# Asking for a layer's first expert weights only when all rows are normalised

## The chip, the cores and the metric

One core of a Trainium2 chip runs the whole program. The metric is device time in microseconds, the median of several executions; one further execution was profiled. PE is TensorE, DVE is VectorE, ACT is ScalarE, POOL is GpSimd and SP is SyncE, which here does nothing but wait and issue transfers. SP, ACT and POOL each have their own transfer queue, and all of them end on the same 16 DMA engines; in the profile q1 is SP's queue, q0 POOL's and q10 ACT's.

## The reference, cut to what matters

Two layers work on 1024 tokens of 1024 features, all in float32. Each layer has a mixer (a gated unit with a short convolution in layer 0, a Conformer convolution in layer 1) and then a grouped mixture of experts. The part around the change is this:

```python
for l in range(DEPTH):
    ...
    x = x + g1[:, None, :] * y                      # end of the mixer
    h = modulate(rms_norm(x, norm_ffn_g[l]), sh2, sc2)
    x = x + g2[:, None, :] * grouped_moe(h, router_w, router_bias, moe_w_gate[l],
                                         moe_w_up[l], moe_w_down[l])

def grouped_moe(h, ...):
    scores = sigmoid(t @ router_w)                  # 16 experts in 4 groups
    ...                                             # best group, then its top 2 experts
    a = silu(t @ w_gate[e]) * (t @ w_up[e])         # 1024 -> 256, for each expert e
    y = (a * gates) @ w_down[e]                     # 256 -> 1024
```

## The kernel before, in words

The mixer ends with an output projection (`project_in`, `x_pieces`, `project`), four pairs of 128-row blocks after one another. While it runs, finished rows of x are stored to memory (L938, on ACT's queue), squared for the norm, and multiplied into the router's logits. As its last matmul ends, the routing begins: ACT makes the last roots and the sigmoid, then writes the normalised rows of blocks 4 to 7 (L960; each counts one on the semaphore `xn_ok`); blocks 0 to 3 were normalised by DVE earlier (L1630). POOL waits for each block on `xn_ok` and stores it to `xn_scratch` in memory (L710), 512 KB a block. Meanwhile DVE's `route` chooses experts, makes a place for each token in tiles of 128 places (two units of 64, each of one expert), and from these the token ids (`TOKI`, L1777).

POOL then waits until all eight stores have landed, does a one-element add that marks this wait (L731, `met`), waits for the ids, copies those of the first tile (L771) and gathers the tile's 128 rows of 4 KB from `xn_scratch` (L719, semaphore `xg_in`). Later tiles are gathered in quarter rows (L725). TensorE transposes the first tile (L1336), ACT evicts it (L874), and the first gate/up product (L1385, `first_gate_up`) runs after waiting for expert 0's gate and up weights; `first_down` (L1398) waits for its down weights. TensorE fills the time before with matmuls that keep it warm (L1292). Then come the tile loops.

The expert weights go through four buffers, 3 MB each: gate and up 1 MB each (L514, L515), down 1 MB (L522). SP issues them in a fixed order, and an issue waits until its buffer is free:

- expert 1 of the layer, during the mixer, before `experts`;
- then a wait for the last projection matmul (`full`) and others long met, which frees buffer 0;
- `experts`: expert 0 into buffer 0; a wait for the gathered first tile (`xg_in`); expert 2; waits for x's pieces, the normalised rows and x's stores, which free buffer 3 (it lies on x); expert 3; and then experts 4 to 15 as the loops empty the buffers.

ACT also asks, as routing starts, for the gate rows of the layer (`gate_rows`, L822, 512 KB written from one row to all partitions), and in layer 1 for the final norm's row (L863, the same size).

Of the kernel before, what the change touches and what calls it, by code (L numbers as in the profile page):

```python
# [137 lines left out]
def trunk(nc, i, out):  # L138
    with ExitStack() as ctx:
# [3 lines left out]
        def sem(name):  # L143
            return ctx.enter_context(nc.semaphore(name))
# [194 lines left out]
        xn_ok = sem("xn_ready")  # L339
# [153 lines left out]
        def _(sp):  # L493
# [15 lines left out]
            def gate_up_weights(l, n):  # L509

                e, b = EG * (n % EG) + n // EG, n % NEB
                g = i["moe_w_gate"][l, e].rearrange("(p k) f -> p k f", p=P)
                u = i["moe_w_up"][l, e].rearrange("(p k) f -> p k f", p=P)
                sp.dma_start(WXP[:, 3 * b, :, :], g).then_inc(up_in[b], 16)  # L514
                sp.dma_start(WXP[:, 3 * b + 1, :, :], u).then_inc(up_in[b], 16)  # L515

            def down_weights(l, n):

                e, b = EG * (n % EG) + n // EG, n % NEB
                at = b * EXP  # L520
                wd = WX[:, at + 2 * KC * FE:at + EXP].rearrange("p (k n) -> p k n", k=2)
                sp.dma_start(wd, i["moe_w_down"][l, e].rearrange("(k p) n -> p k n", p=P)  # L522
                             ).then_inc(down_in[b], 16)

            def expert(l, n):
                gate_up_weights(l, n)
                down_weights(l, n)

            def experts(l):
                expert(l, 0)  # L530
                sp.wait_ge(xg_in, 16 * (l + 1))
                expert(l, 2)

                sp.wait_ge(xtr2, 16 * (l + 1))
                sp.wait_ge(xn_ok, 8 * (2 * l + 2))
                sp.wait_ge(x_out, 64 * (l + 1))
                expert(l, NEB - 1)
                sp.wait_ge(tab_ok, l + 1)

                def last_tile_of(n):  # L540

                    return sp.value_load(RT[0:1, n + 1:n + 2], min_val=1, max_val=MAXT)
                before = None
                for n in range(NEB, NE):
                    done = last_tile_of(n - NEB)
                    sp.wait_ge(gu[l], done)
                    gate_up_weights(l, n)
                    if before is not None:
                        sp.wait_ge(dn[l], before)
                        down_weights(l, n - 1)  # L550
                    before = done
                sp.wait_ge(dn[l], before)
                down_weights(l, NE - 1)
                return sp.value_load(RT[0:1, 0:1], min_val=1, max_val=MOST)
# [14 lines left out]
            def reload(l, nt, b):  # L569
# [3 lines left out]
                sp.dma_start(X[:, b, :], xs_dram[P * b:P * b + P, :]).then_inc(x_back[b], 16)  # L573

            nt = experts(0)

            def weights1(n):
# [43 lines left out]
            sp.wait_ge(full, USED1[-1])  # L621
            sp.wait_ge(free["D"], emptied(GROUPS["w1"] + 31))
            nt = experts(1)
            for b in range(NB):
                reload(1, nt, b)
# [1492 lines left out]
```

## Time and profile before

| | |
|---|---|
| median of 3 runs | 1511.41 us (1510.54 to 1511.88) |
| the profiled execution's own time | 1509.8 us |
| its span, first to last instruction | 1508.0 us |
| mean granted TensorE clock | 0.972 |
| busy: PE, DVE, ACT, POOL | 1389.9, 872.7, 481.7, 392.6 us |
| moved by all queues | 293.04 MB, mean 194 GB/s |

The span is shorter than the execution's own time by 1.8 us, which lie before the first and behind the last instruction. Busy times are sums over the span and overlap each other. All times of single instructions are counted from the start of the span. Layer 0's routing lies at about 503 to 540 us, layer 1's at about 1205 to 1243 us.

### The profile page before, as it was taken

To read this page: it belongs to the slowest core of one execution; us is meant where nothing else is said; L and a number is where in the kernel's file an instruction comes from. 1 tells how busy PE (TensorE), PEld (TensorE's weight loads), DVE (VectorE), ACT (ScalarE), POOL (GpSimd) and SP (SyncE) were. 2 spreads that over 40 slices of the span, in tenths; PEclk is the share of its full clock that TensorE was granted. 3 is DMA by queue.
4 is the path that set the end of the run, shared out by engine and by line. 5 is a ranking of instruction groups with operands and counts; after the bars stand their busy time and mean duration, and the time that the engine had idled before them with its cause. 6 is when DMAs were issued, how large, how long until landed. Compare 5 with 4: busy or idle time off the path is not lost.

```text
span 1508.0 us, 18627 instructions
## 1 busy us (share of the span) xinstructions
PE 1389.9 (92%) x5781; PEld 698.5 (46%) x5782; DVE 872.7 (58%) x1476; ACT 481.7 (32%) x763; POOL 392.6 (26%) x590
## 2 busy tenths in 40 slices
PE   5996999999999899999989999999799989998991
PEld 3772543444888533333334433334568843332330
DVE  2447088675342555554537898999953375444553
ACT  3210000000021266666643000011152146665673
POOL 2110000010000166666610000032100036665750
PEclk9998999999999899999999999999999989999995
DMA  9816316764433498999767455546321289999737
GB/s 333 261 61 194 112 42 206 238 198 139 140 140 85 181 324 296 289 316 298 205 189 199 129 155 135 144 109 155 92 94 47 86 316 342 301 367 312 219 77 251
DMA packets 148709, 293.04 MB, mean 194 GB/s; under 512 B 17413, under 2 KB 101473, under 8 KB 140464
## 3 DMA queue, kind: packets, MB, share of 16 engines
q1 hardware_dynamic: 121696, 222.71, 43.9%
q0 software_dynamic: 18736, 55.98, 14.7%
q10 hardware_dynamic: 8224, 13.67, 2.6%
q8 instruction: 32, 0.52, 0.2%
q14 instruction: 21, 0.17, 0.0%
HBM read 243.86 MB, written 48.40 MB: 194 GB/s over the span
## 4 chain that ended last, share of the span: by engine, by line
PE 71%; DVE 16%; DMA 7%; issue 2%; ACT 2%; POOL 1%; DVEq 0%; SPq 0%; ACTq 0%; POOLq 0%
PE bank L1192 20%; PE bank L1275 18%; PE bank L1354 16%; PE bank L1374 7%; DVE R L2042 5%; DMA xsum_scratch<-R,TSUM 3%; DVE WX L1588 3%; PE bank L1484 2%; DVE R L1565 2%; PE bank L1213 1%; DMA R<-xn_scratch,TCUR 1%; PE bank L1142 1%; DMA xsum_scratch<-R,TCUR 1%; PE bank L1155 1%; PE bank L1363 1%
## 5 line engine op out<-in xcount | busy, mean ns | idle before, releaser
L1192 PE MATMUL bank<-HTR,WX 128*128 128x512 f32 x1024 | 451.5, 597 | 0.0
L1192 PEld LDWEIGHTS bank<-HTR,WX 128*128 128x128 f32 x1024 | 192.1, 191 | 239.2 <-issue 238.9
L1354 PE MATMUL bank<-WX,R 128*64 x640 | 283.2, 595 | 4.9 <-ACT R L868 4.9
L1356 PE MATMUL bank<-R 128*64 128x512 f32 x640 | 283.2, 595 | 0.0
L1275 PE MATMUL bank<-WX,R 128*128 128x256 f32 x1024 | 229.2, 383 | 9.3 <-DMA WX<-in_conf_w 7.1
L2042 DVE SCALAR_TENSOR_TENSOR R<-R,PT 128x512 f32<-128x512 f32 (+18 forms) x288 | 231.3, 803 | 10.2
L1275 PEld LDWEIGHTS bank<-WX,R 128*128 128x128 f32 x1024 | 193.4, 191 | 39.4 <-DMA WX<-in_conf_w 7.5
L725 POOL DMA_INDIRECT R<-xn_scratch,TCUR x168 | 188.0, 1119 | 42.9 <-issue 36.4
L1354 PEld LDWEIGHTS bank<-WX,R 128*64 128x64 f32 x640 | 84.4, 137 | 171.5 <-issue 171.5
L1374 PE MATMUL bank<-WX,R 128*64 x320 | 145.7, 598 | 7.3 <-ACT R L890 5.1
L1376 PE MATMUL bank<-R 128*64 128x512 f32 x320 | 145.8, 599 | 0.0
L1588 DVE SCALAR_TENSOR_TENSOR WX<-WX,CAB 128x256 f32<-128x256 f32 x280 | 135.8, 485 | 10.0
L868 ACT ACTIVATE R<-R,MCT 128x128 f32<-128x128 f32 x336 | 133.5, 481 | 15.9 <-DVE R L1826 15.8
L1826 DVE STREAM_TRANSPOSE R<-R 128x512 f32<-128x512 f32 x84 | 92.1, 1106 | 74.8 <-DMA R<-xn_scratch,TCUR 74.5
L1565 DVE TENSOR_TENSOR R<-bank,R 128x256 f32<-128x256 f32 (+1 forms) x66 | 33.9, 514 | 157.5 <-PE bank L1275 80.5
L694 POOL DMA_DIRECT2D gate_scratch<-WX x16 | 7.8, 489 | 367.0 <-DVE WX L1565 367.0
L883 ACT ACTIVATE R<-WX 128x2048 f32 x42 | 80.2, 1910 | 69.6 <-PE bank L1356 53.2
L1374 PEld LDWEIGHTS bank<-WX,R 128*64 128x64 f32 x320 | 43.8, 138 | 99.6 <-issue 99.6
L928 ACT ACTIVATE HTR<-bank 128x512 f32<-128x512 f32 x32 | 18.9, 595 | 212.8 <-PE bank L1213 212.8
L1356 PEld LDWEIGHTS bank<-R 128*64 128x64 f32 x640 | 84.4, 137 | 0.0
L1844 DVE COPY R<-WX 128x2048 f32 x42 | 53.1, 1265 | 53.3 <-issue 51.9
L890 ACT ACTIVATE R<-WX 128x2048 f32 x40 | 76.3, 1907 | 14.6 <-PE bank L1363 13.6
(246 smaller groups left out, 1286.1 us busy)
## 6 DMA issues: line engine op xcount, KB each, us to landing
WX<-in_ada_w SPq DMA_DIRECT2D x48, 1024.0 KB, 11.7
WX<-in_moe_w_gate SPq DMA_DIRECT2D x32, 1024.0 KB, 7.8
WX<-in_moe_w_up SPq DMA_DIRECT2D x32, 1024.0 KB, 10.5
WX<-in_moe_w_down SPq DMA_DIRECT2D x32, 1024.0 KB, 14.0
WX<-in_conf_w SPq DMA_DIRECT2D x20, 1024.0 KB, 9.9
WX<-glu_scratch SPq DMA_DIRECT2D x64, 260.0 KB, 4.8
WX<-in_hyb_w_in SPq DMA_DIRECT2D x10, 1024.0 KB, 11.8
xsum_scratch<-WX ACTq DMA_DIRECT2D x8, 1024.0 KB, 5.5
```

Of the source, the lines that this page charges most:

```text
L725: pool.indirect_dma_start(out=XG[:, FE * c:FE * c + FE], out_offset=None, in_=xn4_dram, in_offset=bass.IndirectOffsetOnAxis(ap=TCUR4[:, c: ...
L868: ins = act.activation(XT[:, k, :], of(k), ACT.Identity, bias=MCT[:, l, 1, k:k + 1], scale=MCT[:, l, 0, k:k + 1])
L883: act.activation(STILL[:, :, 0:KC // 2, :], WXP[:, bass.ds(b * 3, 2), 0:KC // 2, :], ACT.Copy).then_inc(near_ok[l], 1)
L1192: ins = pe.matmul(dst[:], lhs(k), rhs(k), start=(k == 0), stop=(k == kc - 1))
L1275: ins = pe.matmul(dst[:, QW * b:QW * b + QW], src[:, k, t0:t0 + P], w[:, k, :], start=(k == 0), stop=(k == KC - 1))
L1354: pe.matmul(hid[lane[0]], XT[:, k, lane[0]], WXP[:, bass.ds(at, 2), k, :], start=(k == 0), stop=(k == KC - 1))
L1356: ins = pe.matmul(hid[lane[1]], XT[:, k, lane[1]], STILL[:, :, k, :], start=(k == 0), stop=(k == KC - 1))
L1374: pe.matmul(M[1 + h][lane[0], :], AT[:, k, lane[0]], WX[:, bass.ds(at + (2 * KC * FE + c), HT)], start=(k == 0), stop=(k == 1))
L1376: ins = pe.matmul(M[1 + h][lane[1], :], AT[:, k, lane[1]], STILLD[:, c:c + HT], start=(k == 0), stop=(k == 1))
L1588: ins = dve.scalar_tensor_tensor(out=acc, in0=w[:, k, :], scalar=CAB[:, k, 0:1], in1=acc, op0=ALU.mult, op1=ALU.add)
L1826: dve.transpose(XTQ.rearrange("p (k c t) -> p k c t", k=KC, c=SH)[:, :, 2 * h:2 * h + 2, :], XG.rearrange("p (c q k) -> p k c q", c=SH, k= ...
L2042: link(dve.scalar_tensor_tensor(out=o[:, t0:HT], in0=p[:, HT * h + t0 - d:HT * h + HT - d], scalar=tap(CTAPS - 1 - d), in1=o[:, t0:HT], op ...
```

## The change

One wait is added ahead of the requests for expert 0's weights. SP now waits there until all eight blocks of normalised rows of this layer are written. `xn_ok` counts eight for each norm of the program; `8 * (2 * l + 2)` is the count at which the second norm of layer l is complete. The same wait stands already ahead of expert 3.

```diff
             def experts(l):
+                sp.wait_ge(xn_ok, 8 * (2 * l + 2))
                 expert(l, 0)
                 sp.wait_ge(xg_in, 16 * (l + 1))
                 expert(l, 2)
```

## Rows read from the trace of the kernel before

**Rows 1.** The page: shares of the chain that ended last, by engine.

```profile
PE 71%; DVE 16%; DMA 7%; issue 2%; ACT 2%; POOL 1%; DVEq 0%; SPq 0%; ACTq 0%; POOLq 0%
```

**Rows 2.** Timeline of SP: start us, length us, line, operation, tiles.

```profile
503.13 0.33 SPq L514 DMA_DIRECT2D WX<-in_moe_w_gate  x1
...
531.09 0.33 SPq L514 DMA_DIRECT2D WX<-in_moe_w_gate  x1
...
1205.34 0.33 SPq L514 DMA_DIRECT2D WX<-in_moe_w_gate  x1
```

**Rows 3.** Waits of SP, 500 to 550 us: total us, times, longest us.

```profile
SPq L514 <- DMA R<-xn_scratch,TCUR: 26.7, 1, 26.7
```

**Rows 4.** Timeline of ACT: the normalised blocks 4 to 7, layers 0 and 1.

```profile
510.19 4.25 ACT L960 ACTIVATE R<-WX,RSTD 128x1024 f32<-128x1024 f32 x4
...
1213.14 3.21 ACT L960 ACTIVATE R<-WX,RSTD 128x1024 f32<-128x1024 f32 x3
```

**Rows 5.** Timelines and chain: token ids, first gate/up product, a quarter gather's transfer.

```profile
525.48 0.24 DVE L1777 TENSOR_SCALAR TOKI<-R,SPARE 128x25 uint32<-128x25 f32 x1
...
533.25 6.68 DMA R<-xn_scratch,TCUR
...
533.36 7.10 PE L1385 MATMUL bank<-WX,R 128*128 128x512 f32 x16 [0.70 <-ACT R L874]
...
1227.41 0.24 DVE L1777 TENSOR_SCALAR TOKI<-R,SPARE 128x25 uint32<-128x25 f32 x1
...
1235.80 7.11 PE L1385 MATMUL bank<-WX,R 128*128 128x512 f32 x16 [0.70 <-ACT R L874]
```

**Rows 6.** Timeline of POOL: first store, the add behind all stores, first gather.

```profile
511.61 0.53 POOL L710 DMA_DIRECT2D xn_scratch<-R  x1 [34.83 <-ACT R L960]
...
522.86 0.24 POOL L731 TENSOR_TENSOR PSCR<-PSCR 1x1 f32<-1x1 f32 x1 [6.38 <-DMA xn_scratch<-R]
...
526.27 1.57 POOL L719 DMA_INDIRECT R<-xn_scratch,TCUR  x1 [0.28 <-POOL TCUR L771]
...
1227.48 0.21 POOL L731 TENSOR_TENSOR PSCR<-PSCR 1x1 f32<-1x1 f32 x1 [9.09 <-DMA xn_scratch<-R]
...
1228.31 1.41 POOL L719 DMA_INDIRECT R<-xn_scratch,TCUR  x1 [0.40 <-POOL TCUR L771]
```

**Rows 7.** Windows: busy us of engines, last the clock, DMA share and GB/s.

```profile
503.10:514.50 11.40, 9.31 (x39) 4.81 (x38) 6.95 (x30) 10.38 (x19) 1.59 (x3) 0.72 0.89 322
514.50:522.10 7.60, 6.07 (x23) 2.34 (x21) 7.01 (x27) 0.00 (x0) 1.15 (x2) 0.97 1.01 413
522.10:528.50 6.40, 5.14 (x25) 3.71 (x26) 4.94 (x23) 0.00 (x0) 2.04 (x4) 0.74 0.00 1
...
1212.00:1214.00 2.00, 2.00 (x3) 0.67 (x2) 1.61 (x8) 2.00 (x3) 0.48 (x1) 0.50 0.94 279
...
1216.40:1225.80 9.40, 6.30 (x28) 2.99 (x28) 8.80 (x36) 0.00 (x0) 1.15 (x2) 0.95 1.01 411
1225.80:1230.20 4.40, 3.59 (x17) 3.00 (x18) 2.92 (x14) 0.00 (x0) 1.82 (x3) 0.50 0.02 7
```

**Rows 8.** Queues (packets, MB): 503 to 522.2, 1205 to 1226, 504 to 508.5, 511.5 to 515.5.

```profile
q1 hardware_dynamic: 560, 3.15, 46.0%
q0 software_dynamic: 573, 2.09, 26.6%
q10 hardware_dynamic: 416, 1.57, 20.0%
...
q10 hardware_dynamic: 560, 2.10, 24.5%
...
q1 hardware_dynamic: 208, 1.57, 94.5%
...
q10 hardware_dynamic: 205, 0.83, 50.5%
q1 hardware_dynamic: 203, 0.83, 50.4%
```

## The prediction

> **What bounds the kernel now.** I read the page's chain first, then followed it through the two places the change touches: the end of each mixer's output projection, where routing begins. The chain lies on TensorE for 71% of the span, on VectorE for 16%, on transfers for 7% [rows 1]. A transfer counts only where it is in that 7% or where moving it puts it there.
>
> SP's timeline shows where the new wait goes. In layer 0 SP requests the first expert's gate weights at 503.13 us, as the last projection matmul ends, and up and down behind them; in layer 1 at 1205.34 [rows 2]. Its next request, expert 2, is at 531.09 [rows 2], and SP's waits say that it then stood 26.7 us for the first gathered tile [rows 3]. So SP is idle around the edited line, and nothing behind it in its queue could run sooner.
>
> Then the reader of those weights. The first gate/up matmul starts at 533.36 in layer 0, held by ScalarE's eviction and not by a transfer, and at 1235.80 in layer 1 [rows 5]. The weights were asked for 30 us ahead.
>
> The chain between is VectorE's routing: token ids end at 525.72 (525.48 + 0.24) and 1227.65 (1227.41 + 0.24) [rows 5]. GpSimd needs those ids, and all normalised rows stored to memory, before it gathers. Its timeline shows both conditions: the small add that waits for the stores runs at 522.86 and 1227.48, the first gather at 526.27 and 1228.31 [rows 6]. So the stores have 2.6 us to spare in layer 0 (525.72 less 523.10, the add's end) and none in layer 1, where the add ends at 1227.69, 0.04 us after the ids.
>
> Last, the transfers. The engines are full, 413 and 411 GB/s, until 522.1 and 1225.8, then still (1 and 7 GB/s) until the first gather's bytes flow at 528.5 and 1230.2 [rows 7]. That is a hole of 6.4 and 4.4 us. The change moves 3 MB towards it.
>
> **The change, part by part.** *The wait itself.* It opens when ScalarE has written the last normalised block: 510.19 + 4.25 = 514.44, and 1213.14 + 3.21 = 1216.35 [rows 4]. The request moves by 11.3 us in layer 0 (514.44 less 503.13) and 11.0 us in layer 1. One wait instruction per layer on SP, which idles anyway: 0.
>
> *The three requests that move.* Their SP time, some 1.2 us, falls into the 26.7 us wait. In before the stretch 503.1 to 514.5 is busy for a 0.89 share [rows 7], so bytes start about 1.3 us after the request (0.11 of 11.4 us). After the change they start near 515.7 and 1217.6.
>
> *When do they land?* In layer 0 SP's queue moves 3.15 MB (the weights), GpSimd's 2.09 MB (the four stores), ScalarE's 1.57 MB (1 MB of x and 0.5 MB of gate rows) [rows 8]. With the weights out of the way ScalarE's part is gone by about 513. The stores, requested from 511.61 [rows 6], then have some 2.8 us before the weights' first bytes (1.3 us of start taken off). At 410 GB/s that is 1.1 MB, less what is left of the gate rows; I take 0.8 MB gone, with 0 and 1.1 as ends. What remains is 3.15 + 2.09 - 0.8 = 4.4 MB; at 413 GB/s 10.7 us, so the last byte is in at 526.4. That is 2.1 us ahead of the gather's first byte (528.5). With nothing of the stores gone it is 5.24 MB, 12.7 us, 528.4: just clear. In layer 1 ScalarE's queue has 2.10 MB [rows 8], the final norm's row of 0.5 MB being added, so the stores get a little less; I take 0.7 MB gone, 4.55 MB at 411 GB/s, 11.1 us, 1228.7, which is 1.5 us before 1230.2. With nothing gone, 1230.4: 0.2 us over. If the rate were only the 322 GB/s of the first stretch [rows 7], the ends would be 529.4 and 1231.7, 0.9 and 1.5 us over. An overrun delays a 0.5 MB gather by at most its own length, as the bytes ahead of it are all that is left. So the cost lies between 0 and 2.4 us for both layers; I take 0, because the rate was over 410 in both later stretches, which are the ones most like it.
>
> *The first gate/up matmul.* Even at 1231.7 the weights are 4.1 us ahead of 1235.80; in layer 0 they are 3.9 to 7 us ahead. The down weights are wanted a whole gate/up later. Cost 0. If that cover were gone, each microsecond late would be one on the path. The Trainium skill, "DMA: Bandwidth & Descriptors", section "Rules for kernel authors", speaks against the edit: issue a transfer early and wait on its semaphore late. By that rule giving up 11 us of lead would be a loss; by the rows above the lead that is left still covers it, and the sum would be 0 by both unless the landing slipped by more than 4 us.
>
> *The stores of the normalised rows.* They now run partly ahead of the weights and partly beside them. Both ends: if they go wholly first, they finish near 519 and 1221 (all that is asked for ahead of them included, at 410 GB/s), and GpSimd's add is early; then the gather in layer 1 follows the ids at once, as in layer 0. There it came 0.55 us after the ids (526.27 less 525.72), in layer 1 0.66 us; the gain is 0.1 us, in layer 0 nothing. If the weights went wholly first, the stores would finish last, at 526.4 and 1228.7, against ids at 525.72 and 1227.65: about 0.7 and 1.1 us lost. Between: from 511.5 to 515.5, with x's store and the down weights both queued, ScalarE's and SP's queues each moved 0.83 MB in equal numbers of packets [rows 8]. Gate and up go in packets of 7.5 KB (1.57 MB in 208), the down weights in 4.1 KB (0.83 MB in 203) [rows 8]; the stores' 2.09 MB in 573 are 3.6 KB. With equal turns the stores would get about a third beside gate and up: 1.05 MB during gate and up (7.7 us), the rest at half; in layer 1 1.4 MB then ends at about 1227, as before. I take 0 in layer 0 and -0.1 us in layer 1, nearer the early end, since the stores are queued 3 us ahead of the weights. The skill's same page, section "Queues, rings and completion order", says that each engine takes turns between the queues that have work, a packet at a time. The equal counts agree; by that rule alone layer 1 would gain nothing, and the sum would be 0 instead of -0.1.
>
> *What else lies in the stretch.* x's store, the gate rows and the final norm's row leave earlier; their readers come after the gather. VectorE's, TensorE's and ScalarE's work between 503 and 531 waits for none of the moved bytes: 0. Expert 2's request hangs on the first gather, which stays put.
>
> *Sum:* 0 - 0.1 = -0.1 us on the profiled execution's 1509.8 us, so 1509.7. The median of the runs, 1511.41, is 1.6 us above that execution; the forecast for a median is 1511.41 - 0.1, 1511.3. About 0.2%, 3.0 us, is what a measurement of this kernel can tell from no change.
>
> **The rivals.** *A: no change worth measuring* (forecast), as summed.
>
> *B: the weights run into the first gather* (slower). In the window 1212 to 1214, with broadcast rows in the mix, the engines gave only 279 GB/s [rows 7]. At that rate 4.4 MB take 15.8 us, to 531.5, and 4.55 MB 16.3 us, to 1233.9: 3.0 and 3.7 us over. The first gather then lands that much later, and the quarter gathers, whose 6.68 us transfer is on the chain in layer 0 [rows 5], stand behind it on GpSimd's queue. Price 6.7 us, 1518.1. It decides from a sum of 3.0 us, that is from about 295 GB/s. For it: layer 1's margin is only 1.5 us. Against: 410 GB/s in the comparable stretches; and a late first gather also holds back expert 2's weights, with which the quarter gathers now compete, so part would come back.
>
> *C: the stores were holding the gather* (faster). The add in layer 1 has no slack to the ids, so an execution in which the stores land later pays for it. If the 1.6 us between the profiled execution and the median were wholly that, the change would give 1.6 us, 1509.8: still under 0.2%. To exceed it, the stores would have to be 3.0 us behind the ids in ordinary executions, where this trace has 0.04 us. Price at that point 3.1 us (the 0.1 of the sum with it), 1508.3.
>
> *D: the weights go first* (the stores starve): +1.8 us (0.7 + 1.1), 1513.2; within 0.2%.
>
> *E: the wait changes nothing because it is already met.* Excluded: the last block is written 11 us after the request in both layers.
>
> **Chances and range.** A 0.76, D 0.09, B 0.09, C beyond 0.2% 0.06. Faster by over 0.2% is that part of C, 0.06; slower is B, 0.10 with a remainder of D; the rest, 0.84, is within. The range takes in A with the spread of the runs (1510.54 to 1511.88), C's 1.6 us and D with the 2.4 us of overrun: 1509.3 to 1514.0.
>
> **What would show it.** Right: gate requested near 514.5 and 1216.4; SP's queue idle from 503 to 515; the transfer engines still again by about 526.5 and 1228.7; the first gather at 526.2 to 526.3 and 1228.2 to 1228.3 after its ids, taking as long as now; the first gate/up still released by ScalarE. Wrong: GpSimd's add after the ids (D), transfers with no gap before the gather and a later first tile (B), the first gate/up matmul waiting for a weight transfer, or a difference in the expert loops without any at their start.

## The result and the profile after

The changed kernel takes 1514.97 us (median of 20 executions, 1510.22 to 1519.47) against 1511.41 us for the kernel before (20, 1506.83 to 1513.78). The ratio is 1.0026, with a 95% interval of 1.0016 to 1.0036: slower, by 3.9 us as the ratio has it, with an interval that runs across the 0.2% set as the bound. The forecast was 1511.3 us with a range up to 1514.0, and 0.10 for slower. It is wrong by 3.7 us, and the range missed by 1.0.

The profiled execution took 1515.85 us (span 1514.0), 6.0 us more than the one before. Lines behind the edit are one higher. In the chain's shares TensorE has four points fewer than in [rows 1], and transfers two more:

```profile
PE 67%; DVE 15%; DMA 9%; ACT 3%; issue 3%; POOL 2%; DVEq 0%; ACTq 0%; SPq 0%; POOLq 0%
```

That is no measure of the loss. Four points of the span are 60 us, ten times the difference, and a kernel below that loses nothing (down weights later, 0.9999) has the same 67% and 9%.

**Where the 6.0 us came in.** Two executions drift apart by some microseconds: the ids of layer 1 end at 1227.65 in the kernel before and at 1232.10 in the kernel below with the wait in layer 1 alone, which is the same program up to that wait. So I count from an event that the change doesn't touch, the end of the token ids. They answer to [rows 5]; DVE's timeline of after (start us, length us) has them at

```profile
526.56 0.24 DVE L1778 TENSOR_SCALAR TOKI<-R,SPARE 128x25 uint32<-128x25 f32 x1
...
1229.37 0.24 DVE L1778 TENSOR_SCALAR TOKI<-R,SPARE 128x25 uint32<-128x25 f32 x1
```

They end at 526.80 and 1229.61, 1.08 and 1.96 us later than before. TensorE's timeline shows the rest:

```profile
534.93 7.11 PE L1386 MATMUL bank<-WX,R 128*128 128x512 f32 x16 [0.70 <-ACT R L875]
...
1237.49 1.97 PE L1337 MATMUL bank<-IDENT,R 128*128 128x128 f32 x8 [2.13 <-DMA R<-xn_scratch,TCUR]
1240.16 8.94 PE L1386 MATMUL bank<-WX,R 128*128 128x512 f32 x16 [0.70 <-ACT R L875]
...
1251.44 0.64 PE L1355 MATMUL bank<-WX,R 128*64 x1 [0.84 <-ACT R L869]
```

In layer 1 the first gate/up product starts 10.55 us after the ids, where it was 8.15 [rows 5], and takes 8.94 us, where it was 7.11. That is 2.40 + 1.83 = 4.2 us, and the delay against before, with the 1.96 us that stood there at the ids, is 6.2 us when the next product starts (1251.44, before 1245.25) and 6.0 us at the end. So nothing more is lost in the loops behind. In layer 0 the product is as long as before, 7.11 us; it starts 8.13 us after the ids instead of 7.64. That half microsecond isn't shown to come from the change: with the wait in layer 0 alone it is 7.72 us.

**The wait and the requests.** SP's timeline, against [rows 2]:

```profile
515.62 0.34 SPq L514 DMA_DIRECT2D WX<-in_moe_w_gate  x1
...
1218.39 0.33 SPq L514 DMA_DIRECT2D WX<-in_moe_w_gate  x1
...
1237.46 0.33 SPq L514 DMA_DIRECT2D WX<-in_moe_w_gate  x1
```

and ScalarE's, whose last normalised block opens the wait, against [rows 4]:

```profile
511.28 4.25 ACT L961 ACTIVATE R<-WX,RSTD 128x1024 f32<-128x1024 f32 x4
...
1215.10 3.21 ACT L961 ACTIVATE R<-WX,RSTD 128x1024 f32<-128x1024 f32 x3
```

The requests come as the last block is written (515.53 and 1218.31), as the diff says.

**The stores.** GpSimd's timeline, against [rows 6]; in brackets the idle time before and what ended it:

```profile
512.71 0.53 POOL L711 DMA_DIRECT2D xn_scratch<-R  x1 [34.53 <-ACT R L961]
...
526.25 0.18 POOL L732 TENSOR_TENSOR PSCR<-PSCR 1x1 f32<-1x1 f32 x1 [8.69 <-DMA xn_scratch<-R]
...
527.35 1.57 POOL L720 DMA_INDIRECT R<-xn_scratch,TCUR  x1 [0.28 <-POOL TCUR L772]
...
1232.27 0.18 POOL L732 TENSOR_TENSOR PSCR<-PSCR 1x1 f32<-1x1 f32 x1 [11.92 <-DMA xn_scratch<-R]
...
1232.98 1.02 POOL L720 DMA_INDIRECT R<-xn_scratch,TCUR  x1 [0.40 <-POOL TCUR L772]
```

The small add is the mark of "all stores landed". In layer 0 it ends at 526.43, still 0.37 us ahead of the ids (2.6 us before), so the gather follows the ids by 0.55 us, as before. In layer 1 it ends at 1232.45, **2.84 us behind the ids**, where it was 0.04; the gather starts 3.37 us after the ids instead of 0.66. The chain that ended last (start us, length us) runs through that store now:

```profile
1218.68 13.51 DMA xn_scratch<-R
...
1232.27 0.18 POOL PSCR L732
1232.45 0.14 POOL TCUR L772
...
1232.98 4.47 DMA R<-xn_scratch,TCUR
...
1237.49 1.99 PE bank L1337 x8
```

Here the kernel before had TensorE's two warming matmuls (the profile counts each as two instructions), with no transfer on the chain. The gather itself isn't slower: 4.47 us, before 4.6. So it isn't the weights that run into the gather; the gather starts late.

**Who held the stores.** The transfer queues in four stretches of after (packets, MB, share of 16 engines): 512.5 to 517, layer 0 up to the weights' first bytes; then in layer 1 1215.4 to 1219.6, 1216.4 to 1221.6, and 1221.6 to 1230.5.

```profile
q0 software_dynamic: 306, 1.13, 65.0%
...
q10 hardware_dynamic: 214, 0.78, 78.5%
q0 software_dynamic: 31, 0.13, 7.3%
...
q0 software_dynamic: 211, 0.81, 38.1%
...
q1 hardware_dynamic: 388, 2.51, 67.0%
q0 software_dynamic: 345, 1.23, 34.1%
```

In layer 0 the stores (q0) had 1.13 of their 2.1 MB out before the weights (q1) moved. In layer 1 ScalarE's rows on q10, gate rows and the final norm's row, kept 79% of the engines' time until 1219.6 at 0.91 MB in 4.2 us, 218 GB/s, and the stores moved 0.13 MB. At 1221.6, when the weights' first packets flow, 0.81 MB were gone. From there both queues move roughly as many packets (388 and 345), but a weight packet carries 6.5 KB on average and a store's 3.6: in these 8.9 us the stores got 1.23 MB of 3.74, a third.

**The clock.** Windows (busy us of PE, PEld, DVE, ACT, POOL; then granted clock, DMA share, GB/s) of after:

```profile
514.50:522.10 7.60, 5.81 (x22) 2.24 (x20) 6.95 (x27) 1.03 (x1) 1.68 (x3) 1.00 0.96 330
522.10:528.50 6.40, 4.08 (x23) 2.97 (x23) 5.49 (x24) 0.00 (x0) 1.53 (x3) 0.89 0.96 399
1216.40:1225.80 9.40, 6.69 (x23) 2.54 (x21) 8.64 (x33) 1.91 (x2) 2.21 (x4) 0.99 0.96 339
1225.80:1230.20 4.40, 3.02 (x18) 1.95 (x18) 4.01 (x22) 0.00 (x0) 0.00 (x0) 0.61 1.01 421
...
1234.00:1236.00 2.00, 1.36 (x2) 0.00 (x0) 1.75 (x10) 0.00 (x0) 1.46 (x4) 0.50 0.62 203
...
1242.00:1244.00 2.00, 2.00 (x4) 0.93 (x3) 0.00 (x0) 0.46 (x2) 1.45 (x2) 0.54 1.02 430
1244.00:1246.00 2.00, 2.00 (x6) 0.83 (x5) 0.00 (x0) 0.06 (x1) 0.00 (x0) 1.00 0.98 393
```

and of before, around its first product:

```profile
1234.00:1236.00 2.00, 1.30 (x7) 0.93 (x6) 1.83 (x6) 0.80 (x3) 1.70 (x2) 0.72 0.78 270
1236.00:1238.00 2.00, 2.00 (x5) 0.83 (x5) 1.11 (x2) 2.00 (x7) 1.12 (x1) 1.00 1.02 426
```

Before, the clock was at 1.2 GHz (0.50) while the routing's small matmuls ran, TensorE then worked through the warming matmuls and the transposes without a gap, with 0.70 us for the eviction behind them, and the clock was back at 2.4 GHz when the product ran. After, the warming matmuls end at 1235.36 at 0.50, TensorE stands idle for 2.13 us for the gather, and the product runs at 0.50 until about 1244. That is the other 1.83 us. The first four windows answer to [rows 7]: the hole that the transfer engines had there has gone.

### The profile page after: what moved, and what is told of

Read it like the earlier page. It is cut to its first block, busy times and chain, and to the rows that moved or that the text cites. A ratio compares the mean times of both kernels' runs of the same rounds, so it can differ in the third digit from the quotient of the medians.

```text
span 1514.0 us, 18628 instructions
## 1 busy us (share of the span) xinstructions
PE 1391.9 (92%) x5781; PEld 699.0 (46%) x5782; DVE 872.9 (58%) x1476; ACT 480.7 (32%) x763; POOL 393.8 (26%) x590
## 3 DMA queue, kind: packets, MB, share of 16 engines
q0 software_dynamic: 18736, 55.98, 14.7%
## 4 chain that ended last, share of the span: by engine, by line
PE 67%; DVE 15%; DMA 9%; ACT 3%; issue 3%; POOL 2%; DVEq 0%; ACTq 0%; SPq 0%; POOLq 0%
PE bank L1193 20%; PE bank L1276 18%; PE bank L1355 13%; PE bank L1375 6%; DVE R L2043 5%; DVE WX L1589 3%; DMA R<-xn_scratch,TCUR 3%; DMA xsum_scratch<-R,TSUM 2%; PE bank L1485 2%; DVE R L1566 1%; PE bank L1214 1%; DMA xn_scratch<-R 1%; DMA xsum_scratch<-R,TCUR 1%; PE bank L1143 1%; DMA WX<-in_moe_w_down 1%
## 5 line engine op out<-in xcount | busy, mean ns | idle before, releaser
L869 ACT ACTIVATE R<-R,MCT 128x128 f32<-128x128 f32 x336 | 133.4, 481 | 14.6 <-DVE R L1827 14.6
L929 ACT ACTIVATE HTR<-bank 128x512 f32<-128x512 f32 x32 | 18.9, 595 | 212.7 <-PE bank L1214 212.6
```

The source lines that it names most:

```text
L869: ins = act.activation(XT[:, k, :], of(k), ACT.Identity, bias=MCT[:, l, 1, k:k + 1], scale=MCT[:, l, 0, k:k + 1])
```

## The experiments

Three theories. **S**: the stores share the engines with the moved weights, land behind the ids in layer 1 and hold the gather. **G**: the weights run into the gather itself. **L**: the loss is in the tile loops, or spread. The table has each kernel's median, its ratio to the kernel before with the 95% interval, and three distances from one profiled execution, in layer 1: the end of the add after the ids' end (negative: ahead), TensorE's idle time just before the transposes, and the length of the first gate/up product; last, the time from the ids' end to that product's end. The kernel before had 1511.43 (34 executions), 1512.0 (35) and 1512.11 (29) in the three groups; the ratio compares runs side by side and can differ from the quotient of these medians by 0.1%. The groups ran on three chips. The first has the two layers apart, after the stores, and half packets; the second one more warming matmul, the norm row later (twice), and down later; the third the other four. The changed kernel itself was in none of them, so in the second and third its loss is taken over from the other runs.

| kernel | median us | ratio (95%) | add | idle | product | ids to product's end |
|---|---|---|---|---|---|---|
| before | 1511.41 | 1 | +0.04 | 0 | 7.11 | 15.3 |
| after | 1514.97 | 1.0026 (1.0016 to 1.0036) | +2.84 | 2.13 | 8.94 | 19.5 |
| layer 0 only | 1510.98 | 1.0007 (0.9994 to 1.0020) | -0.11 | 0 | 7.11 | 15.3 |
| layer 1 only | 1515.65 | 1.0031 (1.0019 to 1.0043) | +2.24 | 2.40 | 9.93 | 19.2 |
| after the stores | 1515.70 | 1.0025 (1.0011 to 1.0039) | -3.2 | 2.14 | 9.14 | 19.7 |
| half packets | 1512.03 | 1.0005 (0.9987 to 1.0023) | +1.2 | 0.43 | 7.10 | 15.0 |
| one more warming matmul (two instructions) | 1511.63 | 0.9997 (0.9982 to 1.0012) | +3.7 | 1.14 | 8.80 | 19.3 |
| two more (four instructions) | 1512.35 | 1.0006 (0.9991 to 1.0020) | +2.1 | 0.49 | 7.11 | 16.0 |
| norm row later | 1510.69 | 0.9998 (0.9984 to 1.0013) | +1.2 | 0.65 | 9.69 | 19.0 |
| before, norm row later | 1510.97 | 0.9995 (0.9980 to 1.0009) | -1.2 | 0.95 | 7.11 | 14.7 |
| after the stores, norm row later | 1512.24 | 0.9999 (0.9985 to 1.0014) | -5.8 | 0.53 | 7.11 | 14.6 |
| down later, norm row later | 1511.44 | 0.9999 (0.9986 to 1.0013) | -3.4 | 0 | 7.11 | 15.5 |
| before, more bytes | 1513.20 | 1.0012 (0.9995 to 1.0028) | +1.3 | 0.71 | 9.80 | 18.9 |
| after the gather | 1526.09 | 1.0094 (1.0072 to 1.0116) | -3.1 | 0 | 8.97 | 23.3 |

**One layer at a time.** The wait under a condition, in two kernels.

```diff
+                if l == 0:        # the other kernel: l == 1
+                    sp.wait_ge(xn_ok, 8 * (2 * l + 2))
                 expert(l, 0)
```

> The wait stands in layer 0 alone. Theory S (the stores of the normalised rows share the engines with the weights, land behind the token ids in layer 1 alone, and the first gather waits for them): in layer 0 of the changed kernel the add behind the stores came 0.55 us before the ids, so nothing is lost here: within 1 us of the kernel before, ratio 0.9995 to 1.0007, and layer 1's first gather 0.6 to 0.7 us after its ids. Rival G (the weights run into the first gather and slow its transfer, in both layers): about half of the loss, +2 us, ratio 1.0013. Rival L (the loss arises in the tile loops, not at the stores): cannot say for a single layer, about half.

> The wait stands in layer 1 alone. Theory S: the whole loss, +3 to +5 us, ratio 1.002 to 1.0033; the add behind the stores in layer 1 comes 2 to 3 us after the ids, the first gather 3 us after them, its transfer as long as before (4.5 us), the first gate/up product near 8.9 us instead of 7.1. Rival G: half of the loss, +2 us, with a first gather over 5.5 us. Rival L: half, with the difference appearing after the first tiles.

Layer 0's wait alone costs nothing that can be measured; layer 1's alone is the whole loss. GpSimd's timeline of the kernel with layer 1 only, and behind it TensorE's:

```profile
1234.16 0.18 POOL L733 TENSOR_TENSOR PSCR<-PSCR 1x1 f32<-1x1 f32 x1 [11.28 <-DMA xn_scratch<-R]
```

```profile
1239.32 1.31 PE L1338 MATMUL bank<-IDENT,R 128*128 128x128 f32 x8 [2.40 <-DMA R<-xn_scratch,TCUR]
1241.33 9.93 PE L1387 MATMUL bank<-WX,R 128*128 128x512 f32 x16 [0.70 <-ACT R L876]
```

A late add, an idle TensorE and a slow product again, the last by another path: here the granted clock was at 2.4 GHz (1.00) from 1237.5 until the transposes, and at 1.2 GHz (0.50) from 1240.5 to 1246.5. L falls: layer 0 runs the same loops and loses nothing, and in the changed kernel nothing is added behind the first product.

**Weights asked for behind the stores.** Instead of the new wait, one for all eight stores.

```diff
-                sp.wait_ge(xn_ok, 8 * (2 * l + 2))
+                sp.wait_ge(xn_out[l], 16 * NB)
                 expert(l, 0)
```

> The wait is on the stores having landed instead of on the rows being written, so the weights are requested later still, by some 5 us, but beside no store. Theory S: the stores land near 519 and 1222 (on the clock of the kernel before), the first gather starts 0.55 to 0.66 us after the ids in both layers, and the loss is gone: ratio 0.999 to 1.001. Weights requested at 1222 need 7.7 us at 410 GB/s, to about 1231, so at most 1 us of overlap with the gather. Rival G: later weights collide more, so worse than the changed kernel: +5 us or more, first gather over 6 us. Rival that the lead of the weights is what counts: worse than the changed kernel too, with the first gate/up matmul waiting for a weight transfer.

S alone says that the loss goes. It stayed, at 1.0025, and the reason is in three views of this kernel, GpSimd's timeline, SP's and the chain, one behind the other:

```profile
1225.93 0.22 POOL L732 TENSOR_TENSOR PSCR<-PSCR 1x1 f32<-1x1 f32 x1 [5.84 <-DMA xn_scratch<-R]
```

```profile
1225.93 0.33 SPq L514 DMA_DIRECT2D WX<-in_moe_w_gate  x1
```

```profile
1230.00 7.17 DMA R<-xn_scratch,TCUR
```

The stores land 3.2 us ahead of the ids and the gather starts on time, 0.66 us after them; but the weights, asked for at 1225.93, are now beside it, and its transfer takes 7.17 us instead of 4.6. TensorE idles 2.14 us, as in after, and the product takes 9.14. So G is a real mechanism with the same price; it isn't what happens in the changed kernel, whose gather takes 4.47 us. In layer 0 this kernel's stores land 6.5 us ahead of the ids, the weights are asked for that much sooner, and its product has its 7.11 us.

**Smaller packets.** The changed kernel, with expert 0's gate and up each requested in two halves; TensorE waits for the halves of both.

```diff
+                if n == 0:
+                    for r, w in ((0, g), (1, u)):
+                        sp.dma_start(WXP[:, r, 0:KC // 2, :], w[:, 0:KC // 2, :]).then_inc(c_row, 16)
+                        sp.dma_start(WXP[:, r, KC // 2:KC, :], w[:, KC // 2:KC, :]).then_inc(up_in[b], 16)
+                    return
...
                     pe.wait_ge(up_in[0], loaded(l, 1, 32))
+                    pe.wait_ge(c_row, 16 + 32 * (l + 1))
```

> The changed kernel with expert 0's gate and up weights requested in two halves each, so that their packets are 4 KB like the stores'. Theory S with equal turns by packet: beside the weights the stores get a half of the rate instead of a third; the 1.35 MB of stores that are left when the weights start take 6.6 us instead of 9.8, so in layer 1 the add comes about 3 us earlier, close to the ids, and at most 1.5 us of the loss stays: ratio 1.0000 to 1.0012. Rival (the engines share by bytes, or packet size plays no part): as the changed kernel, 1.0026, with the add 2.5 us behind the ids. Rival G: as the changed kernel.

Queues of this kernel from 1222 to 1227, and then those of after in the same stretch:

```profile
q0 software_dynamic: 302, 1.07, 52.8%
q1 hardware_dynamic: 269, 1.02, 49.9%
```

```profile
q1 hardware_dynamic: 187, 1.40, 66.4%
q0 software_dynamic: 199, 0.72, 35.2%
```

With packets of nearly one size each queue gets half; with the larger ones the weights get two thirds. Same bytes, another share. The first request is as early as in after; those for up and down go out 1.2 to 2.3 us later behind it, but the weights' first bytes come at 1222, with 0.80 MB of the stores out, as in after (0.81). The gather starts 1.76 us after the ids instead of 3.37. (The add ends 1.2 us behind them, of which 0.9 is its own length here; it starts 0.3 us behind.) The ratio is 1.0005, though with an upper end of 1.0023; beside the kernel with layer 1's wait alone, in the same group, the median is 3.6 us lower. The Trainium skill, "DMA: Bandwidth & Descriptors", section "Queues, rings and completion order", has each transfer engine take turns between its queues by the packet; the packet counts of both kernels, 187 to 199 and 269 to 302, agree with that roughly.

**More warming matmuls.** The changed kernel, with one and with two more of them in layer 1 to bridge TensorE's idle time.

```diff
-                keep_warm(2)
+                keep_warm(2 + l)          # the other kernel: 2 + 2 * l
```

> The changed kernel with one more keep-warm matmul ahead of the first tile's transposes, in layer 1 alone. Theory S splits layer 1's loss of 4.2 us in two: 2.4 us until the first gate/up product starts, and 1.8 us because that product runs at half clock after TensorE stood idle for 2.1 us (8.94 us instead of 7.11). The added matmul (1.9 us) fills the idle time, so the clock should be granted again as in the kernel before: product near 7.1 us, ratio 1.0010 to 1.0018. If the lower clock has another reason, the product stays near 8.9 us and the ratio at 1.0026; if the added matmul delays the transposes, above 1.0026.

> The changed kernel with two more keep-warm matmuls in layer 1 (3.7 us) where one (1.9 us) left 1.1 us of idle time. Theory S, clock part: TensorE is busy until the first tile lands, its clock is at full level when the first gate/up product starts, the product takes 7.1 to 7.3 us; what is left is the later gather: ratio 0.9995 to 1.0015. If the product stays near 8.8 us although TensorE did not idle, the idle time is not what holds the clock down.

Both medians are near that of before (0.9997, and 1.0006 with an upper end of 1.0020). The stores stay late in both (3.7 and 2.1 us behind the ids). The profile of the kernel with two more shows what they do:

```profile
1234.95 1.16 PE L1337 MATMUL bank<-IDENT,R 128*128 128x128 f32 x8 [0.49 <-DMA R<-xn_scratch,TCUR]
1236.81 7.11 PE L1386 MATMUL bank<-WX,R 128*128 128x512 f32 x16 [0.70 <-ACT R L875]
```

Idle time 0.49 us, product 7.11: late by about 0.8 us in all. With one more, the profile still has 1.14 us of idle time and an 8.80 us product; that execution took 1514.94 us, the longest of its twelve (from 1507.13), so it doesn't stand for the median. The expectation had a product near 7.1 us and 1.0010 to 1.0018; the profile missed the first, and 0.9997 is better than the second.

**The final norm's row later.** Layer 1 has 0.5 MB more on ScalarE's queue than layer 0. It is taken out there and asked for by SP behind expert 3, once in the changed kernel and once in the one before.

```diff
                 expert(l, NEB - 1)
+                if l == NL - 1:
+                    sp.wait_ge(lg, 4 * l + 4)
+                    sp.dma_start(FGB, on_all(i["final_norm_g"], D)).then_inc(small_in, 16)
...
                 gate_rows(GBF, 2 * l + 1)
-                if l == NL - 1:
-                    act.dma_start(FGB, on_all(i["final_norm_g"], D)).then_inc(small_in, 16)
```

> The changed kernel with the final norm's row (0.5 MB, requested in layer 1 beside the stores) requested after expert 3's weights instead. Theory S: layer 1 differs from layer 0 by these 0.5 MB; without them the stores are 1.3 us or more ahead when the weights come, the add moves from 2.65 us behind the ids to between 0 and 1.3 us behind, and the loss falls to at most 1.5 us: ratio 1.0000 to 1.0010. Rival (layer 1's loss is in its tile loops or in the gather's transfer): ratio stays at 1.0026.

> The kernel before with the final norm's row requested after expert 3's weights. Theory S: the add behind the stores in layer 1 comes over 1 us earlier than the ids instead of 0.04 us after them, worth 0.1 us in a run like the profiled one and up to 1 us where the stores land late: ratio 0.9990 to 1.0003. Rival (0.5 MB more beside the first tiles' gathers costs as much as it saves): 1.0003 to 1.001.

The loss is gone in the median, 0.9998. The queues of the changed kernel with this edit, from 1212 to 1216 and from 1216 to 1219, then GpSimd's add, then TensorE's product:

```profile
q0 software_dynamic: 149, 0.56, 35.0%
...
q0 software_dynamic: 177, 0.65, 58.4%
q1 hardware_dynamic: 19, 0.16, 37.6%
```

```profile
1228.00 0.61 POOL L735 TENSOR_TENSOR PSCR<-PSCR 1x1 f32<-1x1 f32 x1 [9.87 <-DMA xn_scratch<-R]
```

```profile
1236.73 9.69 PE L1387 MATMUL bank<-WX,R 128*128 128x512 f32 x16 [0.98 <-ACT R L876]
```

As the weights' first bytes come, at about 1217.5, 1.1 MB of the stores are out (0.81 in after), like layer 0's 1.13; the gather starts 1.76 us after the ids, not 3.37. The profiled execution still has a slow product; it took 1513.0 us, 2.3 above its median. In the kernel before, the add comes 1.2 us ahead of the ids with this edit, and the median doesn't move beyond the noise (0.9995, 0.9980 to 1.0009): no gain can be measured.

**Behind the stores, norm row later.** Both edits together.

> Weights requested only when the stores have landed, and the final norm's row after expert 3. With the row still there the weights were requested at 1225.93 and ran into the first gather, whose transfer took 7.2 us instead of 4.5. Without it the stores land 1.3 to 2 us earlier; the weights' last byte comes 9 us behind their request, so the overlap with the gather shrinks from 3 us to about 1: gather 5 to 6 us, TensorE idle 0.5 to 1.5 us, ratio 1.0000 to 1.0015. Rival (the lead of the request counts, not the overlap): as with the row, 1.0025.

The stores land 5.8 us ahead of the ids, the weights are asked for at 1224.29 instead of 1225.93, the gather starts 0.67 us after the ids and takes about 4.65 us, the product 7.11, and the ratio is 0.9999. The loss of the kernel that asked behind the stores was the gather's neighbours, then, and not the lost lead: asked for 6.0 us ahead of the ids' end, where the kernel before asks 22.3 us ahead, the weights are in time.

**Down weights later.** The kernel before, norm row later: gate and up as early as ever, the down weights behind the stores.

```diff
-                expert(l, 0)
+                gate_up_weights(l, 0)
+                sp.wait_ge(xn_out[l], 16 * NB)
+                down_weights(l, 0)
```

> The kernel before with the final norm's row later as above, expert 0's gate and up weights at once as before and only its down weights (1 MB) after the stores have landed. Theory S: 1 MB less ahead of the stores, so the add comes 2.5 us or more earlier than in the kernel before in both layers; the down weights, requested near 520 and 1223, land by 524 and 1227, ahead of the first gather and 25 us ahead of their reader: ratio 0.9990 to 1.0003, first gather 0.55 to 0.6 us after the ids, transfer 4.5 us. Rival (any later request of weights costs): as the changed kernel, 1.002 or more.

The add is 3.4 us ahead of the ids and nothing is won, 0.9999: TensorE's path doesn't follow the stores once they are ahead of the ids.

**More bytes in the kernel before.** The final norm's row once more, to a tile that is free there.

```diff
+                    act.dma_start(hv(5), on_all(i["final_norm_g"], D)).then_inc(c_row, 16)
...
+            sp.wait_ge(c_row, 32)         # at the program's end, on SP
```

> The kernel before, weights requested as early as ever, with 0.5 MB more to move in layer 1 beside the stores (the final norm's row a second time, into a tile that nothing reads any more). Theory S says that what counts is when the stores land, whatever the other bytes are: 0.5 MB more at 410 GB/s is 1.3 us, so the add comes 1 to 1.5 us behind the ids, the first gather as much later, and the loss is 0.5 to 3 us (the upper part where the first gate/up product falls to half clock): ratio 1.0003 to 1.0020. Rival (the loss comes from the late request of the weights itself): none of it here, 0.9995 to 1.0005.

The stores come late with no moved weights at all, by 1.3 us; GpSimd's timeline and TensorE's:

```profile
1229.83 0.18 POOL L732 TENSOR_TENSOR PSCR<-PSCR 1x1 f32<-1x1 f32 x1 [10.41 <-DMA xn_scratch<-R]
```

```profile
1237.82 9.80 PE L1387 MATMUL bank<-WX,R 128*128 128x512 f32 x16 [0.70 <-ACT R L876]
```

The first number was expected at 1 to 1.5 us. In the time, 1.0012 with an interval across 1 is no verdict.

**Weights behind the gather.** The one request order where the weights meet neither the stores nor the first gather: expert 0 is asked for when the first tile is in.

```diff
-                expert(l, 0)
                 sp.wait_ge(xg_in, 16 * (l + 1))
+                expert(l, 0)
```

> The wait is on the gathered first tile, so that the cover of the weights is gone on purpose. Gate and up now land 8.3 us behind a request near 531 and 7.8 us behind one near 1233 (as expert 2's did in the kernel before), 6 and 5 us behind the start that the product had. Every theory: the first gate/up matmul waits for a weight transfer, and the loss is 8 to 12 us for both layers, ratio 1.005 to 1.008. The rule that a request may be late as long as its lead covers the transfer would be seen to end here; if the ratio stays under 1.003, the first product is not on the path.

TensorE's timeline:

```profile
538.98 10.17 PE L1385 MATMUL bank<-WX,R 128*128 128x512 f32 x16 [6.69 <-DMA WX<-in_moe_w_up]
...
1251.34 8.97 PE L1385 MATMUL bank<-WX,R 128*128 128x512 f32 x16 [6.83 <-DMA WX<-in_moe_w_up]
```

Here the lead is gone: 6.7 and 6.8 us of waiting for the up weights, and a slow product in both layers, 3.1 and 1.9 us over 7.1. The product ends 9.2 us later after the ids than before in layer 0 (23.9 against 14.7) and 8.0 in layer 1: 17 us in this profile, 14 in the medians, more than the 0.5 to 0.8% that was expected. This is what a late request costs by its own reader, and it is another loss than the change's.

**What is settled and what is open.** Layer 1 carries the loss; in the changed kernel it needs the weights beside stores of which too little is out (it goes with half packets or without the norm's row); and it is paid as TensorE's idle time and a slow clock (the medians are near before's with more warming matmuls though the stores stay late). How firm that is: the intervals of the norm's row later and of one more matmul end below after's, those of half packets and two more matmuls reach a little into it. Half packets have a lossy kernel beside them in their group; for the others the comparison with after goes by way of the kernel before, from chip to chip. Open is how the 4.2 us of the profiled execution split between idle time and clock in the others. One profile shows one execution: those with one more warming matmul and with the norm's row later paid about 4 us in their profile and nothing that can be measured in their medians. Idle times alone don't say when the clock comes back: 0.65 and 0.71 us went with products of 9.7 and 9.8 us, whose transposes ran at 1.97 us, and 0.43 to 0.95 us with 7.1, whose transposes ran at 1.16. Nor do the transposes: with one more warming matmul they took 1.16, and the product behind them 8.80, with the granted clock at 1.00 until 1238.5 and at 0.50 from 1239.5 to 1242.5. What decides it stays open.

## Why the prediction was wrong, by its own steps

**The wait itself: right.** Requests at 515.62 and 1218.39, 11.1 us later than 504.5 and 1207.3, where the last projection's pieces end in this execution; 11.3 and 11.0 were forecast.

**When the weights land: near in layer 0, too early in layer 1.** 526.4 and 1228.7 were forecast, which the offsets at the ids, 1.1 and 2.0 us, move to 527.5 and 1230.7. The weights' last bytes came near 528.4 and 1232.9; their first ones had come 1.9 and 3.2 us after the request and not 1.3. The gather took 4.47 us all the same: rival B, the weights run into the first gather, did not happen in this kernel, where the gather itself started late, at 1232.98, with the weights all but in. It was one request away, as the kernel that asks behind the stores shows.

**The first gate/up matmul isn't held by its weights: right.** It is released by ScalarE's eviction in both layers, as before, and the kernel that asks behind the stores, with the norm's row later, confirms it: 6.0 us ahead of the ids against 11.2, and nothing lost. The rule that was weighed there, to issue a transfer early (the Trainium skill, "DMA: Bandwidth & Descriptors", section "Rules for kernel authors"), pointed to the right side and, in this case, by another way: the lead was not needed by the weights' reader; the early request kept the later stretch clear for the stores.

**"The stores of the normalised rows": the step that failed.** It says "I take 0 in layer 0 and -0.1 us in layer 1, nearer the early end, since the stores are queued 3 us ahead of the weights". Layer 0 was right (the add came 2.3 us nearer to the ids and was still ahead of them). In layer 1 the term, forecast at -0.1, was +2.7 us at the gather (3.37 after the ids less 0.66), of which 2.4 reached the product; even the late end was 1.1. Two things were mis-sized:

- *The end of the full rate is not the release.* The late end set the stores' last byte, 1228.7, against the ids, 1227.65, as if the add ran when the engines come to rest. In the kernel before the engines were nearly still from 1225.8 [rows 7], and the add ran at 1227.48 [rows 6]: 1.7 us lie between, and were in the rows. The queues of the kernel before from 1225.8 to 1227.5 show that the stores weren't done:

```profile
q0 software_dynamic: 11, 0.03, 4.2%
```

  The last few packets trickle in, and the wait is for them. 1228.7 + 1.7 - 1227.65 = 2.75 us is near the measured 2.84, but by luck: it belongs to stores that come wholly last, and they didn't.
- *Being queued first isn't being served first.* The stores were given 2.8 us at 410 GB/s ahead of the weights, 0.7 MB. In fact ScalarE's rows kept the engines at 218 GB/s, only 0.13 MB were out at 1219.6, and the 0.8 MB not before 1221.6. The window with 279 GB/s [rows 7] stood in rival B, where it priced the weights; it belonged here. The "third beside gate and up" was right to the figure: 1.23 of 3.74 MB. By that middle sum the stores end at "about 1227"; moved by the 2.0 us offset, by 2.0 us for the weights' later first byte (1221.6, forecast 1217.6) and by the 1.7 us to the release, that is 1232.7; the add ran at 1232.27.

**The clock: in no term.** The sum follows a late store as far as the gather and no further. The product behind it took 8.94 us instead of 7.11, since TensorE's 2.13 us of idle time came before the clock was back.

**The rivals.** D, "the weights go first (the stores starve)", with 0.09 and +1.8 us, 1513.2, was nearest: its sign came, GpSimd's add after the ids, but in layer 1 alone, and the stores didn't starve; they were held by ScalarE's rows and then got a third beside the weights. Its price was less than half of the 4.2 us at the product's end, 2.40 from the late gather and 1.83 from the clock. C, that the stores already held the gather, is not borne out: stores that land 1.2 or 3.4 us ahead of the ids in the old order bring nothing that can be measured (0.9995 and 0.9999, which leaves room for C's 1.6 us but gives no sign of it). A, no change worth measuring, holds for layer 0 alone. B's threshold is a slip of the sum: by its own terms an overrun of 3.0 us belongs to about 315 GB/s, not 295.

## What to carry to other kernels

A request that is moved later is priced not only against its own reader's slack but against every transfer that it will now stand beside, each with the reader that waits for it; here the stores in layer 1 had no slack, as the add ended 0.04 us behind the ids, and that was the number that decided. Take the share by the packets' sizes, in each layer with its own bytes, and compare the time at which the reader wants them with the time at which the wait was released, not with the end of the full rate. And where a wait comes just before a long product, add what TensorE's clock costs after the gap.

## What the runs showed of the hardware that was not expected

Two queues with work moved roughly equal numbers of packets, so the larger packet took the larger share: 187 and 199 packets were 1.40 and 0.72 MB, and with halved packets 269 and 302 were 1.02 and 1.07 MB. Rows written from one row to all partitions held 79% of the engines' time at 218 GB/s, about half of the 411 GB/s that the kernel before had from 1216.4 to 1225.8. The first bytes of the weights came about 1.9 us after their request in layer 0 and 3.2 us after it in layer 1; why, no run here tells. The last 0.03 MB of 2.1 MB of stores took 1.4 us, from 1225.8 to 1227.2, with the engines otherwise still. And a TensorE gap of 2.1 to 2.4 us before the first product's transposes went with 8.9 to 9.9 us for that product, which ran about half of its time at 1.2 GHz, against 7.1 us wholly at 2.4 GHz.
